# Twenty of a transformer's modulation vectors, made in another stage, by VectorE, with their weights on POOL's queue

## The chip, the cores and the metric

The kernel runs on one core of one Trainium2 chip. The metric is the device time of one launch in microseconds. The core has TensorE (PE) for matmuls, VectorE (DVE), ScalarE (ACT) and GpSimd (POOL), and SyncE (SP), which here only issues DMAs. Each engine runs its own instructions in order and waits on semaphores for the others. DMAs are issued by SP, ACT and POOL, each on a queue of its own, and run on the same 16 DMA engines. TensorE's clock has two levels, 2.4 GHz (granted clock 1.0) and 1.2 GHz (0.5).

## The reference, cut to what matters

Two blocks run one after the other on 256 tokens of width 1024, all in float32. The first has two layers and also carries 256 context tokens; the second has one layer. Every layer begins with modulation vectors: a matrix product of one row, silu(c), with a weight matrix of 1024 x 6144 (24 MB), plus a bias. Cut into pieces of 512 columns that is twelve vectors of 2 MB of weights each.

```python
def _modulation(cvec, w_mod, b_mod):
    m = jax.nn.silu(cvec) @ w_mod + b_mod
    return jnp.split(m[:, None, :], 6, axis=-1)

for l in range(DEPTH):                       # DEPTH = 2
    m_x = _modulation(c, w_mod[l], b_mod[l])
    m_c = _modulation(c_ctx[None, :], w_mod[l], b_mod[l])
    h = _modulate(x, norm1_g[l], m_x[0], m_x[1])
    ...                                      # token mix: attention, Fourier, pooling, gates
    x = x + m_x[2] * mix_x
    h2 = _modulate(x, norm2_g[l], m_x[3], m_x[4])
    x = x + m_x[5] * _peer(h2, ...)          # 128 experts a token, gathered row by row
# second block, one layer
mod = jax.nn.silu(c) @ ada_w[l] + ada_b[l]   # shift1, scale1, gate1, shift2, scale2, gate2
```

`_peer` fetches 128 rows of 4 KB from each of two tables for each of its tokens; with 128 tokens side by side in the partitions, one step of the kernel is one gathered row for each of 128 tokens, 512 KB from either table.

In the second layer (l = 1) the context tokens get no update, so of its vectors 4 to 11 only the row of `c` is needed; vectors 0 to 3 are needed for both.

## The kernel before, in words

The program is written as stages, generators that yield after each unit of work. Every engine walks the same `main` (class `Walk` and its subclasses `Vector`, `Tensor`, `Scalar`, `Pool`, `Sync`) and issues only its own instructions. `run` walks one stage. `weave(front, back, rate)` walks two at once: after each step of the front stage, `rate` units are owed to the back stage (at most 8 are kept), a unit costs 1 or what `at` says, and `("after", s)` holds the back stage until step s of the front. So the order on every engine is fixed in the text; nothing is decided at run time. `fence` makes VectorE and ScalarE wait for each other, and TensorE for both.

The stages in order of time:

1. the first layer's modulation and mix (to about 590 us);
2. gather 1: four tiles of 128 tokens, steps 0 to 529 (`gather`, L2420 for POOL's fetches, L681 for VectorE's dots and sums, L1339 for TensorE's). Woven into it are the context's mix, and then `x_mix`: the second layer's twelve modulation vectors (`modvec(1, ...)` at cost 3.5, rate 1.15), its first norm, projections and gates;
3. the second layer's mix, from about 2394 to 2590 us, by `run` alone, one stage after the other: `modulate` (4 steps), `tok_major` (2), `qkv` for two tiles (6), `attend` (82), `gate_first` (8), `project` (4). `attend` goes head by head, five steps to each: scores on TensorE, their maximum on VectorE, exp on ScalarE, transposes of the head before on TensorE, their copy on VectorE (even heads) or ScalarE (odd ones), and the product with the values on TensorE;
4. gather 2: two tiles, steps 0 to 273, with the rest of the queries, the second block's twelve vectors (`modvec(2, ...)`, about steps 124 to 140), SP's loads of the second block's rows (`second_mu`), a hold at step 148, and then the second block's norm and its z blocks;
5. the second block's recurrence and attention, no DMAs to speak of; `close`, `project`;
6. gather 3: two tiles, steps 0 to 273, with queries alone woven in.

`modvec` makes one vector so: SP loads the bias and 2 MB of weights into one of the weight buffers (runs of 2 KB), TensorE multiplies 8 x (128 x 512) with 2 columns of silu(c) (1 for the second block), VectorE adds the bias (2x512 or 1x512), and ScalarE stores the result to `mod_scratch` in HBM, from where later stages fetch it as a row.

A gather step: POOL fetches a row of `down` (4 buffers), VectorE multiplies it with the token's row and sums (128x1024), 18 steps later POOL fetches the row of `up` (4 buffers), TensorE adds one half of it to PSUM through a scaled identity matrix, and VectorE the other (128x512). POOL waits for the buffers to be free.

Weight buffers: three of 2 MB; the third lies where the gathers keep their row buffers, so in gathers only two are used. PSUM has eight banks, handed out by rings.

Of the kernel before, what the change touches and what calls it, by code (L numbers as in the profile page):

```python
# [22 lines left out]
def const_tables():  # L23
# [39 lines left out]
    for q in range(4):  # L63
# [14 lines left out]
         "attend": [3, 4, 5, 6], "prep": [3, 4, 5], "step": [0, 1, 2]}  # L78
# [53 lines left out]
class Walk:  # L132
# [3 lines left out]
    def __init__(self, e, K):  # L136
        self.e, self.K, self.S = e, K, K.S
        self.got, self.put, self.known, self.latest, self.before = {}, {}, {}, None, None
        self.uses = [0] * 8
        self.rings = {k: Ring(v) for k, v in RINGS.items()}  # L140
        self.ring = self.rings["wide"]
        self.slots = {k: Ring(v) for k, v in SLOTS.items()}
        self.slot = self.slots["three"]
        self.wuse, self.wfull = [0] * 3, [0] * 3
        self.rows, self.units = 0, 0
        self.base, self.shared = 0, 0

# [143 lines left out]
    def modvec(self, l, at, js):  # L291
        yield from self.units_of(len(js))

# [107 lines left out]
    def store(self):  # L401
        pass

    def main(self):
# [25 lines left out]
        T0 = BG + 9216  # L430
# [61 lines left out]
        def x_mix():  # L492
            yield from self.at(3.5, self.modvec(1, T0, range(12)))
# [36 lines left out]
        self.run(self.modulate(1, A["norm1_g"][1], 0, 1, HTx))  # L530
        self.fence()
        self.run(self.tok_major(1, 256, 160, lambda i: K.H2[:, 2 + i, 256:416], (HTx,)))
        self.fence()
        self.small_weights(1)
        tm = temps(area((BG, BG + 2048), (L1E, NB)))
        for t in (2, 3):
            self.run(self.qkv(1, t, zrow(t), tm, None, KTx, VVx))
        self.small_done()
        self.fence()
        self.run(self.attend(4, att_bufs(area((BG, BG + 2048), (L1E, NB))), QT, [(KTc, VVc), (KTx, VVx)], AT))  # L540
        self.fence()
        self.run(self.gate_first(1, MX, ga, area((L1E, NB))(256), AT))
        self.fence()
        self.run(self.project(1, 0, MX, area((L1E, NB))(512)))
# [12 lines left out]
        def queries_then_second(queries):  # L557
            yield from queries
            yield from self.peer_topk(1, 1, pt, QA)
            self.fence()  # L560
            self.second_keys()
            yield from self.modvec(2, K.H2R + 2048, range(12))
            self.fence()
# [37 lines left out]
        self.fence()  # L601
        self.run(self.close())
        self.fence()
        self.run(self.project(2, 0, K.HT2, area((BG, NB))(512)))
# [58 lines left out]
class Vector(Walk):  # L663
# [39 lines left out]
    def begin(self):  # L703
        K, S = self.K, self.S
        self.e.memset(K.token_v, 0.0).then_inc(*self.inc(S.vec))
        self.wait_ge(*self.next(S.const_in, 32))
        self.wait_ge(*self.next(S.silu_sig))
        self.tt(K.svb, K.svb, K.cv, M, inc=self.inc(S.silu))
        self.wait_ge(*self.next(S.x_in, 16 * 7))

    def modvec(self, l, at, js):
        K, S = self.K, self.S
        m = 2 if l < 2 else 1
        for j in js:
# [10 lines left out]
            yield  # L725

# [607 lines left out]
class Tensor(Walk):  # L1334
# [36 lines left out]

    def modulate(self, l, g, i0, who, HT):
# [580 lines left out]
class Scalar(Walk):  # L1953
# [55 lines left out]

    def norm_scale(self, x, o, junk):  # L2010
# [379 lines left out]
class Pool(Walk):  # L2390

    def gather(self, tiles, tables, gelu, rows):
# [257 lines left out]
def semaphores(nc, ctx):  # L2650
# [5 lines left out]
    S.const_in, S.silu_sig, S.silu, S.x_in = one("const_in"), one("silu_sig"), one("silu"), one("x_in")  # L2656
    S.bias_in, S.mod_out = several("bias_in", 2), several("mod_out", 2)
# [92 lines left out]
```

## Time and profile before

| | |
|---|---|
| median of 3 runs | 5065.44 us (5054.91 to 5072.1) |
| profiled execution, device time | 5034.84 us |
| its span, first to last instruction | 5032.3 us |
| PE busy | 3640.1 us (72%) |
| VectorE busy | 2661.7 us (53%) |
| ScalarE busy | 805.9 us (16%) |
| POOL busy | 1956.1 us (39%) |
| mean granted TensorE clock | 0.823 |
| DMA | 1331.26 MB, mean 265 GB/s |

How to read the profile: its page cuts the span into 40 slices of 126 us, with one digit for each engine's busy share in tenths. A digit averages over stages that are bound by different things, so stages are read by windows of time. A row of a group of instructions has its line, engine, operation, what it writes and reads, count, then busy time and mean duration, then the idle time of the engine just before them and what ended it. DMAs are listed with the time from issue to landing. POOL's indirect DMAs count as busy POOL time; a plain DMA on SP or ACT doesn't.

### The profile page before, as it was taken

What the parts mean: (1) busy time and instruction counts of PE and PEld (TensorE: products, weight loads), DVE (VectorE), ACT (ScalarE), POOL (GpSimd) and SP (SyncE); (2) the same over time, 40 slices, a digit from 0 to 9 for tenths busy, and PEclk for the clock granted to TensorE, in tenths of its full rate; (3) what the DMA queues carried; (4) which work ended last, traced back from release to release, by engine and by line L of the source; (5) the groups of instructions that cost most, each with busy time, mean ns of one, the idle gap of its engine ahead of it and who ended that gap; (6) DMA issues with size and microseconds to landing.
All of it is one profiled execution on the core that took longest, in us unless ns stands there. A gap on an engine that the chain in (4) does not pass through costs nothing. (4 is left out here: it accounts for less than half of the span.)

```text
span 5032.3 us, 35037 instructions
## 1 busy us (share of the span) xinstructions
PE 3640.1 (72%) x10558; PEld 1824.6 (36%) x10558; DVE 2661.7 (53%) x5605; ACT 805.9 (16%) x1936; POOL 1956.1 (39%) x2052
## 2 busy tenths in 40 slices
PE   4779587887676586776676768576678885687676
PEld 1348342454332112541453222221356653432111
DVE  1211468455689745556226762666353322667676
ACT  1111111211111102211211110111131100111111
POOL 0000166544466544546005752565000000466775
PEclk8869789998876697887578999777779986899757
DMA  5135499999999998999228998999300002799999
GB/s 195 62 95 134 158 357 332 348 341 327 355 384 363 333 393 303 321 332 372 87 82 323 402 361 304 384 394 354 115 1 1 1 1 84 283 379 368 402 405 349
DMA packets 488488, 1331.26 MB, mean 265 GB/s; under 512 B 39928, under 2 KB 139512, under 8 KB 487792
## 3 DMA queue, kind: packets, MB, share of 16 engines
q0 software_dynamic: 294912, 1073.87, 56.2%
q1 hardware_dynamic: 186376, 229.29, 13.7%
q10 hardware_dynamic: 7016, 25.88, 1.5%
q8 instruction: 87, 1.43, 0.1%
q14 instruction: 97, 0.79, 0.0%
HBM read 1327.72 MB, written 1.17 MB: 264 GB/s over the span
## 5 line engine op out<-in xcount | busy, mean ns | idle before, releaser
L1339 PE MATMUL ps<-arena 128*128 128x256 f32 (+12 forms) x9980 | 3527.4, 506 | 1084.9 <-DMA arena<-in_peer_up,arena 349.2
L1339 PEld LDWEIGHTS ps<-arena 128*128 128x128 f32 (+5 forms) x9980 | 1729.8, 201 | 2826.9 <-issue 1463.3
L681 DVE SCALAR_TENSOR_TENSOR arena<-arena,ps 128x1024 f32<-128x1024 f32 x1024 | 1243.4, 1217 | 412.8 <-DMA arena<-in_peer_down,arena 236.9
L2420 POOL DMA_INDIRECT arena<-in_peer_down,arena x768 | 740.3, 964 | 1538.0 <-DVE arena L685 852.6
L2420 POOL DMA_INDIRECT arena<-in_peer_up,arena x768 | 729.9, 950 | 506.4 <-PE ps L1339 308.4
L1958 ACT ACTIVATE arena<-arena 128x128 f32<-128x128 f32 (+5 forms) x1251 | 445.7, 385 | 2269.8 <-PE ps L1339 910.0
L2420 POOL DMA_INDIRECT arena<-in_peer_u,arena x256 | 241.6, 944 | 892.8 <-DVE arena L685 801.0
L681 DVE SCALAR_TENSOR_TENSOR ps<-arena,ps 128x512 f32<-128x512 f32 x635 | 478.6, 754 | 109.5 <-DMA arena<-in_peer_up,arena 77.4
L668 DVE TENSOR_TENSOR arena<-ps,arena 128x512 f32<-128x512 f32 (+3 forms) x198 | 135.5, 684 | 697.3 <-PE ps L1339 664.9
L1958 ACT ACTIVATE arena<-ps 128x512 f32<-128x512 f32 (+3 forms) x345 | 175.1, 508 | 1158.8 <-PE ps L1339 875.1
L1345 PE MATMUL ps<-arena 128*128 128x128 f32 (+2 forms) x578 | 133.6, 380 | 301.3 <-DVE arena L668 238.6
L668 DVE TENSOR_TENSOR arena<-arena,ps 128x256 f32<-128x256 f32 (+2 forms) x136 | 74.4, 547 | 442.5 <-PE ps L1339 432.8
L2420 POOL DMA_INDIRECT arena<-in_peer_v,arena x256 | 244.1, 954 | 127.1 <-PE ps L1339 80.1
L668 DVE TENSOR_TENSOR arena<-arena 128x512 f32<-128x512 f32 (+8 forms) x416 | 257.2, 618 | 57.7 <-ACT arena L1958 38.9
L1345 PEld LDWEIGHTS ps<-arena 128*128 128x128 f32 (+2 forms) x578 | 98.2, 191 | 374.0 <-issue 165.0
L1958 ACT ACTIVATE arena<-ps,arena 128x256 f32<-128x256 f32 (+2 forms) x140 | 71.2, 509 | 664.1 <-PE ps L1339 439.0
L1958 ACT ACT_TABLE_LOAD x86 | 110.3, 1283 | 120.7 <-DVE arena L676 61.6
L685 DVE COPY arena<-ps 128x512 f32<-128x512 f32 (+4 forms) x65 | 39.0, 600 | 149.0 <-PE ps L1339 140.2
L689 DVE TENSOR_REDUCE arena<-ps 128x1 f32<-128x512 f32 (+2 forms) x50 | 30.3, 606 | 155.2 <-PE ps L1339 155.1
L681 DVE SCALAR_TENSOR_TENSOR arena<-arena 128x1024 f32<-128x1024 f32 (+5 forms) x71 | 54.1, 762 | 85.3 <-DMA arena<-mod_scratch 82.3
L947 DVE MAX8 arena<-ps 128x8 f32<-128x128 f32 x128 | 28.6, 286 | 108.9 <-PE ps L1339 106.8
L681 DVE DVE_READ_ACCUMULATOR arena<-arena,ps 128x1 f32 x1024 | 84.6, 83 | 0.0
(31 smaller groups left out, 467.8 us busy)
## 6 DMA issues: line engine op xcount, KB each, us to landing
arena<-in_w_mod SPq DMA_DIRECT2D x24, 2048.0 KB, 12.9
arena<-in_w_in SPq DMA_DIRECT2D x72, 512.0 KB, 11.1
arena<-in_w_in SPq DMA_DIRECT2D x14, 2048.0 KB, 16.0
arena<-in_w_pq SPq DMA_DIRECT2D x12, 2048.0 KB, 10.4
arena<-in_ada_w SPq DMA_DIRECT2D x12, 2048.0 KB, 14.4
arena<-in_w_out SPq DMA_DIRECT2D x8, 2048.0 KB, 9.6
arena<-mod_scratch ACTq DMA_DIRECT2D x30, 512.0 KB, 7.4
arena<-in_peer_down,arena POOLq DMA_INDIRECT x768, 6.8
```

What stands on the lines that cost most here:

```text
L668: self.e.tensor_tensor(o, a, b, op).then_inc(*(inc or self.inc(self.S.vec)))
L681: self.e.scalar_tensor_tensor(o, a, s, b, op0, op1, accum_out=accum).then_inc(*(inc or self.inc(self.S.vec)))
L685: self.e.tensor_copy(o, a).then_inc(*(inc or self.inc(self.S.vec)))
L689: self.e.tensor_reduce(o, a, AX, op).then_inc(*(inc or self.inc(self.S.vec)))
L947: e.max(v[j][:, 0:8], src[j]).then_inc(*self.inc(S.vec))
L1339: return self.e.matmul(o, l, r, start=start, stop=stop)
L1345: ins = self.e.transpose(o, x, self.K.ident)
L1958: self.e.activation(o, i, f, bias=bias, scale=scale, accum_out=accum).then_inc(*(inc or self.inc(self.S.act)))
L2420: self.e.indirect_dma_start(out=o, out_offset=None, in_=table, in_offset=bass.IndirectOffsetOnAxis(ap=idx.bitcast(U32), axis=0)).then_inc( ...
```

## The change

Twelve vectors in `x_mix` become four, and `modvec(2, ...)` leaves gather 2. The other eight of the second layer and the twelve of the second block are made by a new stage `modsum`, woven into the second layer's mix at rate 0.85. For each vector and each half of its weights (1 MB), POOL issues a plain DMA; VectorE multiplies four blocks of 128x512 by a column of silu(c) and adds them up in SBUF (128x512); TensorE sums the 128 partitions of the result by one matmul with a column of ones; VectorE adds the bias, SP is not involved, and ScalarE stores the vector. Both halves of the third weight buffer serve as half buffers, the sums are double, the bias buffer is single. Around it: the mix works with six PSUM banks in place of eight and two weight buffers in place of three, a memset writes the column of ones, and `close` uses six banks.

```diff
@@ main
-            yield from self.at(3.5, self.modvec(1, T0, range(12)))
+            yield from self.at(3.5, self.modvec(1, T0, range(4)))
...
-        self.run(self.modulate(1, A["norm1_g"][1], 0, 1, HTx))
...
+        def x_second():
+            yield from self.modulate(1, A["norm1_g"][1], 0, 1, HTx)
...
+        vectors = [(1, j) for j in range(4, 12)] + [(2, j) for j in range(12)]
+        self.weave(x_second(), self.modsum(K.H2R, vectors), 0.85, rings=("most", "few"), slots=("two", "third"))
...
-            yield from self.modvec(2, K.H2R + 2048, range(12))
-            self.fence()
...
+        self.ring = self.rings["most"]
         self.run(self.close())
@@ Vector
+        def part(n, half):
+            l, j = vectors[n]
+            c = 0 if l < 2 else 2
+            self.halves_in += 1
+            self.wait_ge(S.sums_in[half], 16 * ((self.halves_in + 1) // 2))
+            w = K.wbuf[2][:, 2048 * half:2048 * half + 2048].rearrange("p (k n) -> p k n", n=512)
+            for k in range(4):
+                col = K.svb[:, 4 * half + k, c:c + 1]
+                if half == 0 and k == 0:
+                    self.ts(acc[n % 2], w[:, k, :], col, None, M, None)
+                else:
+                    self.stt(acc[n % 2], w[:, k, :], col, acc[n % 2], M, AD, inc=self.inc(S.acc_made) if half and k == 3 else None)
+            self.mark(("sums", self.halves_in))
+
+        def finish(n):
+            b = made[n]
+            self.wait_ge(*self.full(b))
+            self.wait_ge(*self.next(S.sum_bias, 16))
...
+            self.tt(md, b.ap[0:1, :], bias, AD, inc=self.drain(b))
+            self.mark(("sum bias", n))
+
+        for n in range(len(vectors)):
+            part(n, 0)
+            yield
+            if n:
+                made.append(self.bank())
+                yield
+            part(n, 1)
+            yield
+            if n:
+                finish(n - 1)
+                yield
...
@@ Tensor
+            self.mm(b.ap[0:1, :], K.small[:, 57:58], K.arena[:, at + 1024 + 512 * (n % 2):at + 1536 + 512 * (n % 2)], True, True).then_inc(*self.fill(b))
...
@@ Pool
+        self.settled()
+        for n, (l, j) in enumerate(vectors):
...
+            for half in range(2):
+                self.halves_in += 1
+                if self.halves_in > 2:
+                    self.wait_ge(*K.marks["sums", self.halves_in - 2])
+                self.e.dma_start(K.wbuf[2][:, 2048 * half:2048 * half + 2048].rearrange("p (k n) -> p k n", n=512),
+                                 rows[:, 4 * half:4 * half + 4, :]).then_inc(S.sums_in[half], 16)
+            if n:
+                self.wait_ge(*K.marks["sum bias", n - 1])
+            self.e.dma_start(K.arena[0:1, at:at + 512], biases[0, cs].partition_broadcast(1)).then_inc(S.sum_bias, 16)
+            yield from self.units_of(4 if n else 2)
+        yield from self.units_of(4)
```

## Rows read from the trace of the kernel before

**Rows 1.** The page: DMA's busy tenths in 40 slices of 126 us, and GB/s.

```profile
DMA  5135499999999998999228998999300002799999
GB/s 195 62 95 134 158 357 332 348 341 327 355 384 363 333 393 303 321 332 372 87 82 323 402 361 304 384 394 354 115 1 1 1 1 84 283 379 368 402 405 349
```

**Rows 2.** Windows of gather steps: 352-384, 480-512, gather 2's 112-144, gather 3's 112-144.

```profile
core 0: us, PE busy (x) PEld busy (x) DVE busy (x) ACT busy (x) POOL busy (x), PEclk, DMA share, GB/s
1760.40:1900.00 139.60, 111.76 (x225) 23.21 (x224) 64.49 (x109) 13.86 (x39) 58.69 (x63) 0.94 1.02 393
2275.50:2357.50 82.00, 57.48 (x66) 14.40 (x65) 63.72 (x99) 12.64 (x34) 57.99 (x62) 0.66 1.02 407
2943.60:3140.70 197.10, 151.31 (x321) 38.01 (x320) 61.91 (x98) 16.61 (x41) 66.73 (x65) 0.93 0.86 312
4604.60:4701.50 96.90, 64.60 (x129) 22.39 (x128) 62.29 (x114) 16.76 (x39) 61.53 (x64) 0.95 0.90 351
```

**Rows 3.** VectorE's dots, one a step, in the first two of these windows.

```profile
L681 DVE SCALAR_TENSOR_TENSOR arena<-arena,ps 128x1024 f32<-128x1024 f32 x33 | 39.6, 1201 | 0.9 <-ACT ps L1958 0.9
...
L681 DVE SCALAR_TENSOR_TENSOR arena<-arena,ps 128x1024 f32<-128x1024 f32 x32 | 39.1, 1222 | 16.8 <-DMA arena<-in_peer_down,arena 16.8
```

**Rows 4.** Windows of the second layer's mix: norm to qkv, attend, project.

```profile
2394.00:2443.60 49.60, 20.78 (x74) 13.65 (x74) 13.50 (x29) 11.43 (x27) 0.00 (x0) 0.60 0.50 178
2443.60:2543.00 99.40, 76.82 (x264) 61.54 (x264) 20.85 (x45) 19.84 (x44) 0.00 (x0) 0.50 0.06 22
...
2559.50:2589.50 30.00, 27.79 (x64) 12.02 (x64) 5.95 (x11) 0.20 (x1) 0.00 (x0) 1.00 0.26 88
```

**Rows 5.** Waits in attend: who waited for whom, us in total, times, longest.

```profile
DVE arena L689 <- PE ps L1339: 64.6, 16, 5.4
ACT arena L1958 <- DVE arena L674: 61.5, 14, 5.8
```

**Rows 6.** Timeline of VectorE in attend: start us, us, instruction [idle before].

```profile
2461.11 0.69 DVE L689 TENSOR_REDUCE arena<-ps 128x1 f32<-128x512 f32 x1 [5.37 <-PE ps L1339]
2461.83 0.15 DVE L674 TENSOR_SCALAR arena<-arena 128x1 f32<-128x1 f32 x1
2462.09 0.69 DVE L685 COPY arena<-ps 128x512 f32<-128x512 f32 x1
2466.65 0.69 DVE L689 TENSOR_REDUCE arena<-ps 128x1 f32<-128x512 f32 x1 [3.87 <-PE ps L1339]
```

**Rows 7.** Timeline of SP's queue in gather 2, behind the last vector's weights.

```profile
3127.65 0.36 SPq L2516 DMA_DIRECT2D arena<-in_mu_prev  x1
...
3133.32 16.36 SPq L2432 DMA_DIRECT2D arena<-in_w_in  x2
```

**Rows 8.** Groups of VectorE by form, whole run.

```profile
L668 DVE TENSOR_TENSOR arena<-ps,arena 1x512 f32<-1x512 f32 x12 | 8.1, 679 | 123.2 <-PE ps L1339 123.2
L681 DVE SCALAR_TENSOR_TENSOR arena<-arena 128x512 f32<-128x512 f32 x10 | 6.9, 694 | 0.3
```

**Rows 9.** Timeline of POOL in gather 1: two DMAs, one behind the other.

```profile
2118.31 0.94 POOL L2420 DMA_INDIRECT arena<-in_peer_up,arena  x1 [16.38 <-PE ps L1339]
2119.55 0.94 POOL L2420 DMA_INDIRECT arena<-in_peer_down,arena  x1 [0.30 <-issue]
```

**Rows 10.** One indirect load of 512 KB (983.7 us): ns, and us to landing.

```profile
L2420 POOL DMA_INDIRECT arena<-in_peer_down,arena x1: 936/936/936, 983.7 to 983.7; - x1
...
DMA to landing us min/median/max: 4.2/4.2/4.2
```

**Rows 11.** SP's four loads in_w_mod (2 MB, 200-290 us), three in_w_in (512 KB, 393-400).

```profile
DMA to landing us min/median/max: 8.3/8.5/10.1
...
DMA to landing us min/median/max: 4.0/5.4/6.6
```

**Rows 12.** Timeline in gather 1: a two-input VectorE instruction, POOL's DMA beside it.

```profile
805.48 2.29 DVE L668 TENSOR_TENSOR arena<-arena 128x2048 f32<-128x2048 f32 x1
805.63 2.95 POOL L2420 DMA_INDIRECT arena<-in_peer_down,arena  x1 [0.30 <-issue]
```

More of the change, by code:

```diff
@@ L146, in __init__ @@
         self.base, self.shared = 0, 0
+        self.halves_in = 0
     def wait_ge(self, sem, value):
@@ L705, in begin @@
         self.e.memset(K.token_v, 0.0).then_inc(*self.inc(S.vec))
+        self.memset(K.small[:, 57:58], 1.0)
         self.wait_ge(*self.next(S.const_in, 32))
@@ L725, in modvec, with modsum @@
             yield
+    def modsum(self, at, vectors):
+        K, S = self.K, self.S
+        bias, md = K.arena[0:1, at:at + 512], K.arena[0:1, at + 512:at + 1024]
+        acc = [K.arena[:, at + 1024 + 512 * a:at + 1536 + 512 * a] for a in range(2)]
+        made = []
+        def part(n, half):
[15 more added lines that the diff above has]
+            self.wait_ge(*self.next(S.sum_bias, 16))
+            for i in range(2):
+                self.wait_ge(S.mod_out[i], self.got.get(S.mod_out[i].name, 0))
+            self.got[S.mod_out[n % 2].name] += 16
+            self.tt(md, b.ap[0:1, :], bias, AD, inc=self.drain(b))
[11 more added lines that the diff above has]
+                yield
+        made.append(self.bank())
+        yield
+        yield
+        finish(n)
+        yield
+        yield
+        for i in range(2):
+            self.wait_ge(S.mod_out[i], self.got[S.mod_out[i].name])
     def norm_scale(self, o, w):
@@ L1370, in modvec, with modsum, total @@
             yield
+    def modsum(self, at, vectors):
+        K, S = self.K, self.S
+        def total(n):
+            b = self.bank()
+            self.wait_ge(*self.vacant(b))
+            self.wait_ge(*self.next(S.acc_made))
+            self.mm(b.ap[0:1, :], K.small[:, 57:58], K.arena[:, at + 1024 + 512 * (n % 2):at + 1536 + 512 * (n % 2)], True, True).then_inc(*self.fill(b))
+        for n in range(len(vectors)):
+            yield
+            if n:
+                total(n - 1)
+                yield
+            yield
+            if n:
+                yield
+        total(n)
+        yield
+        yield
+        yield
+        yield
     def modulate(self, l, g, i0, who, HT):
@@ L2008, in modvec, with modsum, store @@
             yield
+    def modsum(self, at, vectors):
+        K, S = self.K, self.S
+        def store(n, b):
+            l, j = vectors[n]
+            self.wait_ge(*self.drained(b))
+            latest = self.latest
+            self.e.dma_start(K.modd[2 * l:2 * l + 1, 512 * j:512 * j + 512], K.arena[0:1, at + 512:at + 1024]).then_inc(*self.inc(S.mod_out[n % 2], 16))
+            self.latest = latest
+        for n in range(len(vectors)):
+            yield
+            if n:
+                b = self.bank()
+                yield
+            yield
+            if n:
+                store(n - 1, b)
+                yield
+        b = self.bank()
+        yield
+        yield
+        store(n, b)
+        yield
+        yield
     def norm_scale(self, x, o, junk):
```

41 lines of the change are left out of this document (26 added, 15 removed).

## The prediction

> **What bounds the kernel now.** I read the page's slices first, then the windows by stage, then the waits inside the one stage that receives the new work. The slices [rows 1] show three kinds of stage. In the gathers the DMA engines are full (DMA digit 9, 320 to 400 GB/s); in two short mixes before the gathers they are almost idle (the dip at slices 19 and 20, 87 and 82 GB/s, is the second layer's mix); in the recurrence they move nothing. The change takes weight loads out of two full stretches and puts them into that dip, so it asks two questions: what a vector costs where it is, and whether the dip is a stage with room or a chain with gaps.
>
> In the two full stretches TensorE and the DMA engines share the cost [rows 2]: where the second layer's modulation is made the DMA share is 1.02 and 393 GB/s; where the second block's is made it is 0.86 but TensorE is busy 151.3 of 197.1 us. Steps of the gather run at 2.56 us each with nothing beside them (32 dots of 128x1024 in 82.0 us), at 4.36 us in the first stretch (32 in 139.6) [rows 2, 3], and at 6.2 us in the second (32 in 197.1, steps 112 to 144) [rows 2].
>
> The mix is a latency chain. Its attention takes 99.4 us in which VectorE is busy 20.85 us and TensorE 76.8, at a granted clock of 0.50, the lower level of 1.2 GHz [rows 4]; VectorE waits 64.6 us for TensorE's scores in 16 waits and ScalarE 61.5 us for VectorE's row maxima [rows 5]. A head takes 5.5 to 6 us (5.54 from reduce to reduce in [rows 6]): a reduce and a small scale on VectorE every head, a copy every other one [rows 6]. Idle VectorE time is plentiful (78 us), but the new work needs 20 vectors x 8 sums.
>
> **What goes: eight vectors out of the first gather.** I walked the order that `weave` gives. Before, twelve vectors at cost 3.5 and rate 1.15 take gather steps 350 to 383; after, four of them take 350 to 359 and everything behind moves 24 steps earlier, past no hold (276 is long past), so 24.3 steps at 4.36 us become 24.3 at 2.56 us [rows 2, 3]: 24.3 x 1.80 = **44 us**. The start-up of the stretch stays, as four vectors stay. Spreading the whole excess over steps 336 to 384 (214.4 us against about 129) gives 7.1 us a vector, 57 us; I keep 40 to 57.
>
> **What goes: twelve vectors out of the second gather.** The last gather of the kernel is the same loop without them. Its steps 112 to 144 take 96.9 us where the second gather's take 197.1 us [rows 2]: 100 us. But some 13 us of the 197.1 lie after the vectors, when SyncE issues the second block's rows and first z weights (3127.65 on) [rows 7]; those remain. So 87, rounded to **88 us**, range 80 to 100. After the change the hold at step 148 meets 8 owed units instead of 7, so the norm and two z blocks come in one burst: a few us, inside that range. Sum of the gains: 132 us.
>
> **What comes: one round of the new sum.** A vector is eight 128x512 multiply-adds with both tensors in SBUF; such an instruction takes 694 ns [rows 8], its pitch behind the previous one is some 0.73 us, so a half costs 2.92 us, a vector 5.84, plus a bias add of 679 ns [rows 8] (0.72 with its pitch). The eight matmuls with 2 or 1 columns become one; it waits for a sum that was ready long before.
>
> What decides is the order on POOL's queue. For vector n it issues half 0, half 1, then waits for the bias add of n-1 before it reloads the single bias buffer; behind that wait are both halves of n+1. VectorE makes the bias add of n-1 after part(n, 1). So from the third vector on, the weights of n+1 are asked for only when both halves of n are used up: two half buffers, no prefetch. A round is therefore
>
> - the wait for POOL to wake, 0.15 us, and the bias DMA ahead, 1.24 us: POOL's two DMAs in rows 9 start 1.24 us apart;
> - half 0 from issue to landing. An indirect load of 512 KB with nothing else moving lands in 4.2 us [rows 10]. The 2 MB of a vector, same 2 KB runs, on SyncE's queue land in 8.3 to 8.5, three 512 KB loads on it in 4.0, 5.4 and 6.6 [rows 11]; from 4.0 to 8.4 for 1.5 MB is 2.9 us a MB, so half 0 needs 4.2 + 1.5, say 5.8 us. Half 1 lands 3 us behind, under part(n, 0);
> - 2.92 + 2.92 + 0.72 us of VectorE;
> - the attention's own VectorE work outside the wait: 0.85 us a head and 0.72 every other one, some of it in the wait, and what TensorE keeps VectorE waiting: 1.3 us;
> - semaphores 0.3 us.
>
> Sum: 1.39 + 5.8 + 6.56 + 1.3 + 0.3 = **15.35 us**. While VectorE stands at a half that isn't there, the row maxima are queued behind it, and ScalarE and TensorE wait for those; the round is on the path.
>
> No row shows a plain DMA on POOL's queue. From below: the bias costs nothing, the attention hides whole: 0.15 + 5.8 + 6.56 + 0.7 = 13.2. From above: half a MB in 2 KB runs is four times the descriptors of one gather, and if POOL's 0.94 us [rows 9] went by their number a half would take 3.75 us to issue: 15.35 + 2.8, and a little for half 1, 19. I take 15.35, since the rows give no growth of POOL's time with bytes and the 4.2 us already hold its 0.94.
>
> The Trainium skill ("DMA: Bandwidth & Descriptors", Anatomy of one DMA — SWDGE (gpsimd) path) gives 2.0 us plus bytes over 436 GB/s for such a DMA. That would be an estimate of 4.4 us for half 0 where my rows make 5.8; the sum below would be 24 us less.
>
> **The sum for the mix.** At rate 0.85 the 82 units run from step 2 to step 97 of the mix's 106. Steps 1 to 12 (49.6 us [rows 4]) take ten units: six parts, two bias adds, one exposed load; 19 us of sums in a chain with 36 us of idle VectorE, half of it hidden, plus 3 us of the load: +13 (5 to 25). Steps 13 to 94, the attention, take units 11 to 78, which is vectors 3 to 19: 17 rounds x 15.35 = 261 us in place of 99.4: **+162 us**. TensorE's clock there is already at its lower level [rows 4], so it can't fall. The last units and the wait for the two last stores: +3. Free: the ring of six banks, the weight slots (the second half of w_out now loads after `gate_first`, 8.3 to 8.5 us by rows 11, under the first half's two outputs of 6.9 us each in [rows 4]'s last window), the memset and `close` on six banks. Sum +178 us.
>
> Net: +178 - 132 = **+46 us**. The profiled execution spans 5032.3 us and took 5034.8; so 5078 by its span. The median of the three runs shown is 5065.44, 0.6% above it; on that the forecast is 5111 us.
>
> **The rivals.**
> (a) *The weights come in time.* If POOL ran a vector ahead, a round would be the larger of the sums with the attention, about 8.3 us, and 5.8 + 2.9 + 0.3 = 9.0 for one half buffer: 17 x 9.0 - 99.4 = +54, +70 with the ends, -132: -62, **5003 us**, faster. It decides from a round of 12.7 us downwards, where 17 rounds cost what the gathers give back. For it: VectorE's 78 idle us and 22 GB/s in the attention [rows 4]. Against it: the order of POOL's waits. 12%.
> (b) *A short round and larger gains.* 13.2 us and 57 + 95: 224 - 99 + 13 + 3 - 152 = -11, **5054 us**, about no change. 16%.
> (c) *POOL issues slowly.* 19 us a round: 323 - 99 + 16 - 132 = +108, **5173 us**. For it a row of the trace: beside a two-input TENSOR_TENSOR of 2.29 us a POOL DMA takes 2.95 us instead of 0.94 [rows 12], and the new sums are two-input instructions. Most issues, though, fall when VectorE stands waiting for that very load. 18%. The Trainium skill says the same of the port that VectorE and GpSimd share ("SBUF — State Buffer", SBUF: two separate sides): the one that comes second waits until the other's instruction ends. The trace agrees in the row just named.
> (d) *The vectors weren't what slowed the gathers*, so that the stretches stay long. Against it: the same loop without them is 100 us shorter. 2%, about 5200.
>
> **How the numbers follow.** My forecast, a round of 14 to 17 us, has 52%: 5088 to 5139 by the rounds alone, some 15 us more to either side by the gains. What this kernel's measurement can tell from no change is about 0.3%, 15 us. Slower by more than that: 52 less 2 at the forecast's lower edge, (c) 18 and (d) 2, together 70%. Within it: those 2 and 9 of (b)'s 16, together 11%. Faster: (a)'s 12 and the other 7 of (b), together 19%. The range leaves (a) outside with 12%, and with 8% the upper part of (c) and (d): 5035 to 5175.
>
> **What would show it.** The attention's stretch grows from 99 us to some 260, with VectorE's idle time ended by DMA arena<-in_w_mod and arena<-in_ada_w, one wait of 5 to 7 us in each round at the first instruction of a half 0 and almost none at half 1; POOL's weight issues come in pairs about 15 us apart, right behind a bias add. The first gather's stretch of modulation shrinks to four vectors, and the second gather's steps 112 to 144 take about 110 us. The forecast is wrong if the pairs are under 12.7 us apart, or if POOL's DMAs take much more than 1 us each.

## The result, and the profile after

The changed kernel takes 5117.47 us (5086.57 to 5129.53, 10 runs) where the kernel before takes 5066.4 us (5036.41 to 5075.56, 10 runs, same chip): a ratio of 1.0102, 95% interval 1.0075 to 1.0129. The change makes it slower, by some 50 us; 5111 was forecast.

The profiled execution spans 5079.6 us, 47.3 us more than before's. New line numbers: L1401 is TensorE's matmul (L1339 before), L691 VectorE's two-input multiply-add (L681), L684 its one-input one (L674), L678 its two-tensor one (L668), L699 the row maxima (L689), L695 the copies (L685), L2043 ScalarE's (L1958), L2515 and L2519 POOL's weight and bias DMAs.

The page's slices after, which answer to [rows 1]: the dip (slices 19 to 21) is three slices long, and holds 133 to 149 GB/s in place of 87 and 82.

```profile
DMA  5134499999999989897433999899400002799999
GB/s 193 61 94 133 169 353 337 353 342 329 356 393 361 337 299 341 299 404 268 149 133 136 325 405 390 323 396 392 159 1 1 1 1 83 255 379 383 390 409 350
```

The mix after in three windows, cut at VectorE's fences: the first steps up to the end of `qkv`, the attention's stage, and the rest up to gather 2's first dot.

```profile
core 0: us, PE busy (x) PEld busy (x) DVE busy (x) ACT busy (x) POOL busy (x), PEclk, DMA share, GB/s
2353.10:2419.20 66.10, 23.59 (x76) 14.20 (x77) 32.07 (x55) 10.27 (x25) 5.79 (x8) 0.62 0.56 198
2419.20:2682.30 263.10, 99.05 (x300) 54.59 (x298) 130.22 (x200) 20.45 (x45) 35.19 (x52) 0.57 0.40 144
2682.30:2794.05 111.75, 82.84 (x292) 58.03 (x292) 35.42 (x106) 14.86 (x29) 3.84 (x4) 0.84 0.38 137
```

The attention's stage before, between the same fences, is the stretch that [rows 4] show, to within 3 us at either end:

```profile
2441.40:2541.20 99.80, 77.26 (x268) 61.90 (x266) 20.79 (x46) 20.52 (x45) 0.00 (x0) 0.50 0.06 22
```

Three more windows after: inside the attention from its first row maximum to its last, and steps 112 to 144 of gather 2 and of gather 3, which answer to [rows 2].

```profile
2432.80:2662.50 229.70, 84.10 (x262) 47.39 (x262) 117.86 (x178) 17.73 (x39) 30.59 (x45) 0.57 0.39 138
...
3087.30:3197.60 110.30, 72.09 (x129) 24.29 (x128) 55.44 (x84) 16.63 (x40) 65.80 (x64) 0.89 1.01 388
4653.50:4750.00 96.50, 64.81 (x129) 22.77 (x129) 62.31 (x113) 16.86 (x39) 62.68 (x65) 0.93 0.91 351
```

Set beside the kernel before, stage by stage, from the starts of the same instructions in both traces:

| stage | before, us | after, us | difference | forecast |
|---|---|---|---|---|
| start to the end of gather 1 | 2394.1 | 2353.1 | -41.0 | -44 |
| second layer's mix, to gather 2's first dot | 257.5 | 440.9 | +183.4 | +178 |
| its parts (first steps; attention; the rest) | 47.3; 99.8; 110.4 | 66.1; 263.1; 111.8 | +18.8; +163.3; +1.4 | +13; +162; +3 |
| gather 2, first to last dot | 830.6 | 746.9 | -83.7 | -88 |
| recurrence, to gather 3's first dot | 827.9 | 819.2 | -8.7 | 0 |
| gather 3 | 722.2 | 719.5 | -2.7 | 0 |

The waits after, from the first row maximum to the last (who waited for whom, us in total, times, longest):

```profile
POOL arena L2519 <- DVE arena L678: 197.9, 15, 17.4
...
PE ps L1401 <- DVE arena L695: 85.6, 7, 22.9
...
DVE arena L684 <- DMA arena<-in_ada_w: 68.3, 11, 7.6
...
PE ps L1401 <- DVE arena L691: 39.2, 6, 8.6
...
DVE arena L684 <- DMA arena<-in_w_mod: 24.4, 4, 6.8
```

Read the first row with the two of L684. POOL stands 197.9 of 229.7 us at the bias DMA, which waits for VectorE's bias add; VectorE stands 92.7 us, 15 times, once a round, at the first instruction of a half 0, which waits for weights. In [rows 5] VectorE's idle time ended at TensorE's scores; now TensorE waits 85.6 us for VectorE's copies, which are queued behind that load. It also comes to the matmul with the column of ones before the sum is ready, and stands there 39.2 us in six waits for the multiply-adds; the prediction had the sum ready long before. Little hangs on it here: VectorE's row maxima wait only 8.9 us for TensorE in this window.

One round in the timeline after (start us, us, instruction, idle before):

```profile
2468.32 0.68 DVE L678 TENSOR_TENSOR arena<-ps,arena 1x512 f32<-1x512 f32 x1
...
2469.11 0.69 DVE L699 TENSOR_REDUCE arena<-ps 128x1 f32<-128x512 f32 x1
2469.30 0.52 POOL L2519 DMA_DIRECT2D arena<-in_b_mod  x1 [11.74 <-DVE arena L678]
2469.82 1.52 POOL L2515 DMA_DIRECT2D arena<-in_w_mod  x2
...
2475.40 0.49 DVE L684 TENSOR_SCALAR arena<-arena 128x512 f32<-128x512 f32 x1 [5.42 <-DMA arena<-in_w_mod]
2475.92 2.33 DVE L691 SCALAR_TENSOR_TENSOR arena<-arena 128x512 f32<-128x512 f32 x3
2478.35 0.69 DVE L695 COPY arena<-ps 128x512 f32<-128x512 f32 x1
2479.10 3.06 PEld L1401 LDWEIGHTS ps<-arena 128*128 128x128 f32 x12 [10.68 <-DVE arena L695]
...
2479.15 3.12 DVE L691 SCALAR_TENSOR_TENSOR arena<-arena 128x512 f32<-128x512 f32 x4
2482.40 0.68 DVE L678 TENSOR_TENSOR arena<-ps,arena 1x512 f32<-1x512 f32 x1
```

From bias add to bias add it is a ring: the add ends at 2469.00, POOL wakes 0.30 us later, the bias DMA takes 0.52, half 0 is used 5.58 us after its issue, the two halves with the copy between them take 7.00, the next add 0.68: 14.08 us. POOL's queue gives the rounds, each a bias and a pair of weight DMAs; from 2454.77 to the fifteenth bias behind it (2678.56) the mean is 14.9 us. Over all 17 rounds of the attention's stage, from the bias add at 2418.57 to the one at 2677.59, it is 15.2 us, as the first two take 19.4 and 15.8:

```profile
2454.77 0.52 POOL L2519 DMA_DIRECT2D arena<-in_b_mod  x1 [13.79 <-DVE arena L678]
...
2496.83 0.53 POOL L2519 DMA_DIRECT2D arena<-in_b_mod  x1 [11.41 <-DVE arena L678]
2497.34 1.54 POOL L2515 DMA_DIRECT2D arena<-in_ada_w  x2
2511.08 0.53 POOL L2519 DMA_DIRECT2D arena<-in_ada_b  x1 [12.20 <-DVE arena L678]
```

The weight DMAs (1 MB each) between the first and the last row maximum, by their line:

```profile
DMA to landing us min/median/max: 5.6/6.7/8.2
```

### The profile page after: what moved, and what is told of

It is laid out like the page before. It is cut to its first block, busy times and chain, and to the rows that moved or that the text cites. A ratio compares the mean times of both kernels' runs of the same rounds, so it can differ in the third digit from the quotient of the medians.

```text
span 5079.6 us, 34703 instructions
## 1 busy us (share of the span) xinstructions
PE 3550.8 (70%) x10278; PEld 1802.4 (35%) x10278; DVE 2783.1 (55%) x5765; ACT 811.0 (16%) x1937; POOL 1998.2 (39%) x2112
## 3 DMA queue, kind: packets, MB, share of 16 engines
q8 instruction: 85, 1.39, 0.1%
## 4 chain that ended last, share of the span: by engine, by line
PE 22%; DMA 19%; DVE 10%; POOL 6%; issue 5%; ACT 2%; SPq 1%; DVEq 0%; ACTq 0%; POOLq 0%
PE ps L1401 22%; DMA arena<-in_peer_up,arena 7%; POOL arena L2551 6%; DMA arena<-in_peer_v,arena 5%; DVE arena L691 4%; DVE arena L678 3%; DMA arena<-in_peer_down,arena 2%; DMA arena<-in_w_mod 1%; DMA arena<-in_ada_w 1%; DMA arena<-in_peer_u,arena 1%; ACT arena L2043 1%; DMA arena<-in_w_oc 1%; SPq L2563 1%; DMA arena<-mod_scratch 1%; PE ps L1407 1%
## 5 line engine op out<-in xcount | busy, mean ns | idle before, releaser
L1401 PE MATMUL ps<-arena 128*128 128x256 f32 (+11 forms) x9700 | 3439.4, 507 | 1205.9 <-DMA arena<-in_peer_up,arena 366.6
L1401 PEld LDWEIGHTS ps<-arena 128*128 128x128 f32 (+5 forms) x9700 | 1710.5, 205 | 2875.6 <-issue 1428.1
L691 DVE SCALAR_TENSOR_TENSOR arena<-arena,ps 128x1024 f32<-128x1024 f32 x1024 | 1244.6, 1218 | 464.4 <-DMA arena<-in_peer_down,arena 287.1
L2043 ACT ACTIVATE arena<-arena 128x128 f32<-128x128 f32 (+5 forms) x1250 | 448.3, 385 | 2167.3 <-PE ps L1401 1012.8
L691 DVE SCALAR_TENSOR_TENSOR ps<-arena,ps 128x512 f32<-128x512 f32 x635 | 478.8, 754 | 117.8 <-DMA arena<-in_peer_up,arena 84.5
L678 DVE TENSOR_TENSOR arena<-ps,arena 128x512 f32<-128x512 f32 (+3 forms) x198 | 135.5, 684 | 515.7 <-PE ps L1401 481.1
L2043 ACT ACTIVATE arena<-ps 128x512 f32<-128x512 f32 (+3 forms) x345 | 174.8, 507 | 1161.9 <-PE ps L1401 859.1
L678 DVE TENSOR_TENSOR arena<-arena,ps 128x256 f32<-128x256 f32 (+2 forms) x136 | 74.4, 547 | 468.9 <-PE ps L1401 460.9
L678 DVE TENSOR_TENSOR arena<-arena 128x512 f32<-128x512 f32 (+8 forms) x416 | 257.3, 619 | 38.9 <-ACT arena L2043 20.0
L691 DVE SCALAR_TENSOR_TENSOR arena<-arena 128x512 f32<-128x512 f32 (+4 forms) x211 | 159.4, 755 | 88.0 <-DMA arena<-mod_scratch 77.8
L2043 ACT ACTIVATE arena<-ps,arena 128x256 f32<-128x256 f32 (+2 forms) x140 | 71.1, 508 | 797.5 <-PE ps L1401 443.0
L695 DVE COPY arena<-ps 128x512 f32<-128x512 f32 (+4 forms) x65 | 39.0, 600 | 145.8 <-PE ps L1401 139.0
L684 DVE TENSOR_SCALAR arena<-arena 128x1 f32<-128x1 f32 (+7 forms) x138 | 33.2, 240 | 119.3 <-DMA arena<-in_ada_w 74.7
L691 DVE DVE_READ_ACCUMULATOR arena<-arena,ps 128x1 f32 x1024 | 85.1, 83 | 0.0
## 6 DMA issues: line engine op xcount, KB each, us to landing
arena<-in_w_in SPq DMA_DIRECT2D x72, 512.0 KB, 10.9
```

The lines of the kernel that those rows point to most:

```text
L678: self.e.tensor_tensor(o, a, b, op).then_inc(*(inc or self.inc(self.S.vec)))
L684: self.e.tensor_scalar(o, a, s1, None, op0).then_inc(*(inc or self.inc(self.S.vec)))
L691: self.e.scalar_tensor_tensor(o, a, s, b, op0, op1, accum_out=accum).then_inc(*(inc or self.inc(self.S.vec)))
L695: self.e.tensor_copy(o, a).then_inc(*(inc or self.inc(self.S.vec)))
L1401: return self.e.matmul(o, l, r, start=start, stop=stop)
L2043: self.e.activation(o, i, f, bias=bias, scale=scale, accum_out=accum).then_inc(*(inc or self.inc(self.S.act)))
```

## The experiments

The theory is the prediction's: the wait for VectorE's bias add on POOL's queue keeps the next vector's weights from being asked for, so every round pays a landing, and the row maxima stand behind it. The rivals: that the sums themselves are too much for VectorE at this density; that bytes or POOL's issuing set the round; that the banks and weight buffers which the mix gives up are what it misses. Ratios are to the kernel before, run on the same chip in the same job.

| kernel | us (runs) | ratio, 95% interval | mix, us |
|---|---|---|---|
| changed kernel | 5117.47 (10) | 1.0102 (1.0075 to 1.0129) | 440.9 |
| e7_wait_kept | 5101.75 (7) | 1.0092 (1.0062 to 1.0122) | 431.3 |
| e3_half_bytes | 5082.74 (10) | 1.0045 (1.0020 to 1.0070) | 407.1 |
| e8_twelve_no_prefetch | 5043.05 (10) | 0.9977 (0.9951 to 1.0004) | 334.3 |
| e4_later_and_spread | 5025.42 (7) | 0.9926 (0.9896 to 0.9956) | 349.0 |
| e1_bias_later | 5017.75 (8) | 0.9919 (0.9893 to 0.9945) | 342.3 |
| e9_sixteen | 5012.33 (10) | 0.9903 (0.9873 to 0.9932) | 317.6 |
| e5_only_twelve | 5001.35 (6) | 0.9893 (0.9856 to 0.9930) | 284.8 |
| e6_half_the_sums | 4973.49 (4) | 0.9849 (0.9808 to 0.9890) | 308.3 |
| e2_no_sums | 4919.11 (4) | 0.9726 (0.9682 to 0.9770) | 258.0 |

**The order on POOL's queue.** The bias DMA of vector n-1 goes behind the two half loads of vector n, so that the wait that it needs stands behind them too.

```diff
             for half in range(2):
                 ...
-            if n:
-                self.wait_ge(*K.marks["sum bias", n - 1])
-            self.e.dma_start(K.arena[0:1, at:at + 512], biases[0, cs].partition_broadcast(1)).then_inc(S.sum_bias, 16)
+            if n:
+                self.bias_row(at, vectors, n - 1)
...
+        self.bias_row(at, vectors, n)
+    def bias_row(self, at, vectors, n):
...
+        if n:
+            self.wait_ge(*K.marks["sum bias", n - 1])
+        self.e.dma_start(K.arena[0:1, at:at + 512], biases[0, 512 * j:512 * j + 512].partition_broadcast(1)).then_inc(S.sum_bias, 16)
```

> The changed kernel with one thing different: POOL issues the bias of vector n-1 behind the two half loads of vector n (and waits there for the bias add of n-2), so that no half load stands behind a bias add and both halves of the next vector can be under way while VectorE sums. Theory (the round of about 15 us is the lack of prefetch): a round becomes 5.8 + 2.9 + some 0.7 for one half buffer, about 9.4 us; 17 rounds give back 17 x 5.5 = 94 us, so about 5023 us, ratio to before 0.992; VectorE's waits for in_w_mod and in_ada_w (110 us) nearly vanish. Rival (VectorE's sums woven into the attention set the round, and the load waits only fill what would be TensorE waits): 0 to 20 us back, 5100 or more. A second rival, that POOL's issues beside two-input VectorE instructions are held up: POOL's DMAs take visibly more than the 0.77 us they take in the changed kernel, and a round stays above 11 us, 5050 or more.

It takes 5017.75 us, faster than the kernel before by 0.8%, and its mix is 98.6 us shorter than the changed kernel's. The theory had the time right (5023 expected). POOL's queue in it, where every weight DMA now waits for the multiply-adds that free its own half:

```profile
2441.54 0.78 POOL L2515 DMA_DIRECT2D arena<-in_w_mod  x1 [3.42 <-DVE arena L691]
2445.79 0.76 POOL L2515 DMA_DIRECT2D arena<-in_w_mod  x1 [3.48 <-DVE arena L691]
2446.60 0.53 POOL L2529 DMA_DIRECT2D arena<-in_b_mod  x1
2450.55 0.78 POOL L2515 DMA_DIRECT2D arena<-in_ada_w  x1 [3.42 <-DVE arena L691]
```

A round is 9.01 us here (2441.54 to 2450.55), about what rival (a) had priced, and some 9.8 in the mean, as some rounds take 10 to 13. What the loads still cost, by their line: 15.3 us of waits in 13 places, where the changed kernel has 92.7 in 15.

```profile
who waited for it (us, times):
  DVE arena L691: 7.8, 9
  DVE arena L684: 7.5, 4
...
DMA to landing us min/median/max: 5.4/5.6/10.0
```

**The same edit with the wait kept.** To show that it was the wait and not the place of the bias DMA, this kernel has e1's order with the wait for the add of n-2 ahead of the half loads of n.

```diff
         for n, (l, j) in enumerate(vectors):
...
+            if n > 1:
+                self.wait_ge(*K.marks["sum bias", n - 2])
             for half in range(2):
```

> The kernel of the first experiment with POOL's wait put back: before the half loads of vector n it waits for the bias add of n-2, as in the changed kernel, but the bias DMA itself stays behind the half loads. Theory (the wait for the bias add is what stops the prefetch, not the small DMA in front on the queue): only the 0.52 us of the bias issue is saved in 17 to 18 rounds, about 9 us, so 5108 us, ratio 1.008. Rival (the bias DMA ahead of the weights, or the order on the queue as such, costs the time): near the first experiment, 5020 us, ratio 0.992.

The ratio is back at 1.0092 and the mix at 431.3 us. One wait, 4.5 us a vector (431.3 - 342.3 = 89 over 20), turns the sign. POOL's queue in it shows pairs again, 12.9 and 13.6 us apart:

```profile
2473.21 1.52 POOL L2517 DMA_DIRECT2D arena<-in_w_mod  x2 [11.78 <-DVE arena L678]
2474.72 0.53 POOL L2531 DMA_DIRECT2D arena<-in_b_mod  x1
2486.14 1.52 POOL L2517 DMA_DIRECT2D arena<-in_ada_w  x2 [10.88 <-DVE arena L678]
```

**No sums at all.** The changed kernel with the stage left out; six banks, two weight buffers and the shorter gathers stay. The twenty vectors are not made, and the stages that need them read the first layer's.

```diff
-        self.weave(x_second(), self.modsum(K.H2R, vectors), 0.85, rings=("most", "few"), slots=("two", "third"))
+        self.weave(x_second(), iter(()), 0.85, rings=("most", "few"), slots=("two", "third"))
...
     def take_mod(self, l, who, i):
+        if l == 2 or (l == 1 and i > 1):
+            l = 0
```

> The changed kernel without the new stage: the twenty vectors are not made at all (the rows that need them are read from the first layer's vectors, same size and queue), everything else as changed. Theory by the prediction's terms, as the traces gave them: 41 us from gather 1 and 84 us from gather 2 stay gained, the mix returns to its time before (257 us from gather 1's end to gather 2's start, from 441), so about 5066 - 41 - 84 - 10 = 4931 us, ratio 0.973. Rival (part of the cost of the new kernel is not the sums but six banks, two weight buffers or the burst at the hold): the mix stays 10 us or more above 257, 4945 or more.

4919.11 us, and the mix is 258.0 us long, 0.5 more than before:

```profile
2351.00:2609.00 258.00, 180.10 (x626) 133.12 (x626) 69.06 (x177) 45.57 (x98) 3.74 (x4) 0.66 0.26 94
```

So the whole 183 us in the mix come with the new stage: six banks and two weight buffers by themselves cost nothing that shows. The gathers give back 126 us by this trace (the first one ends 43 us earlier, the second is 83 shorter). The medians differ by 146; the other 20 us are in no stage of the trace, and stay open.

**Half the bytes.** The changed kernel with half loads of 512 KB; VectorE multiplies each of the two blocks that are loaded twice, so it has as many instructions as before.

```diff
-                    self.ts(acc[n % 2], w[:, k, :], col, None, M, None)
+                    self.ts(acc[n % 2], w[:, k % 2, :], col, None, M, None)
...
-                    self.stt(acc[n % 2], w[:, k, :], col, acc[n % 2], M, AD, inc=self.inc(S.acc_made) if half and k == 3 else None)
+                    self.stt(acc[n % 2], w[:, k % 2, :], col, acc[n % 2], M, AD, inc=self.inc(S.acc_made) if half and k == 3 else None)
...
-                self.e.dma_start(K.wbuf[2][:, 2048 * half:2048 * half + 2048].rearrange("p (k n) -> p k n", n=512),
-                                 rows[:, 4 * half:4 * half + 4, :]).then_inc(S.sums_in[half], 16)
+                self.e.dma_start(K.wbuf[2][:, 2048 * half:2048 * half + 1024].rearrange("p (k n) -> p k n", n=512),
+                                 rows[:, 4 * half:4 * half + 2, :]).then_inc(S.sums_in[half], 16)
```

> The changed kernel with half the bytes in each half load (512 KB instead of 1 MB; VectorE multiplies the two blocks that are loaded twice each, the same number of instructions), so the vectors' values are wrong. Theory (the load lies bare in every round): half a MB at 2.9 us a MB is 1.5 us a round, 17 to 18 rounds, so 26 us less than the changed kernel, about 5091, ratio 1.005; VectorE's waits for the loads fall from 110 to about 84 us. Rival (VectorE and the attention set the round): within 5 us of the changed kernel.

5082.74 us, ratio 1.0045, as the theory said; the mix is 33.8 us shorter (1.7 us a vector), VectorE's waits for the loads are 68.3 us in place of 92.7, and the landing is

```profile
DMA to landing us min/median/max: 4.0/4.5/5.0
```

in place of 5.6/6.7/8.2. Here half the bytes take a third off the landing, and most of it stays: a landing that stands on the path is cheaper hidden than halved.

**Half the sums.** e1 with four of VectorE's eight instructions a vector left out.

```diff
-            for k in range(4):
+            for k in (0, 3):
```

> The kernel of the first experiment with two of the four multiply-adds of each half left out (four instructions a vector instead of eight), so the vectors' values are wrong; loads and all else as there. Theory (without the load waits VectorE's own time sets the round, at 0.78 us an instruction): 20 x 4 x 0.78 = 62 us less than the first experiment, 4956 us, ratio 0.979; mix 280 us. Rival (the loads of 1 MB set it, 5.6 us from issue to landing and then 1.6 of sums and 0.7 between): a round falls from 9.1 to 7.9 us only, 20 to 25 us less, about 4995, ratio 0.987, and VectorE waits for the loads again.

4973.49 us. The mix is 34.0 us shorter than e1's, for 80 instructions of 0.752 us (60 us of VectorE less), so a little over half of what is taken off VectorE comes off the mix; the measured ratio of 0.9849 lies between the two expectations, nearer the rival's 0.987 than the theory's 0.979, which lies outside its interval. So VectorE's time alone doesn't set a round. The load waits come back: 36.7 us in 20 places from the first row maximum to the last, where e1 has 15.3.

**Fewer vectors.** e1's order, the twelve of the second block alone in the mix at rate 0.5; the second layer's twelve stay in gather 1.

```diff
-            yield from self.at(3.5, self.modvec(1, T0, range(4)))
+            yield from self.at(3.5, self.modvec(1, T0, range(12)))
...
-        vectors = [(1, j) for j in range(4, 12)] + [(2, j) for j in range(12)]
-        self.weave(x_second(), self.modsum(K.H2R, vectors), 0.85, rings=("most", "few"), slots=("two", "third"))
+        vectors = [(2, j) for j in range(12)]
+        self.weave(x_second(), self.modsum(K.H2R, vectors), 0.5, rings=("most", "few"), slots=("two", "third"))
```

> The kernel of the first experiment (bias behind the half loads) with the second block's twelve vectors alone made in the mix, at rate 0.5, and all twelve of the second layer left to TensorE in gather 1 as before. Theory (in the mix a vector costs the same whatever their number: 85 us for 20 in the first experiment, 4.2 each; in gather 2 it gives back 84 / 12 = 7.0): mix 257 + 51 = 308 us, gather 2 84 us shorter, so 5066 - 33 = 5033 us, ratio 0.993. Rival (at a little over half the density the sums find VectorE's idle time, 2.5 us a vector): mix 288, 5012 us, ratio 0.989.

5001.35 us, 0.9893: the lowest of the complete kernels, where the rival had it. Its mix:

```profile
2399.30:2684.10 284.80, 182.23 (x650) 120.37 (x650) 146.31 (x285) 45.58 (x98) 28.53 (x40) 0.74 0.50 174
```

Twelve vectors cost the mix 27.3 us, 2.3 each, where they give gather 2 back 80 in this trace and 84 in the changed kernel's. In e1 the other eight cost 57.5 us more, 7.2 each, and gather 1 gets 5.1 each for them (41 us in the changed kernel's trace, 50 in e1's): at that density a vector is paid nearly in full.

**Sixteen.** e1's order, with the second layer's vectors 8 to 11 beside the twelve, at rate 0.67.

```diff
-            yield from self.at(3.5, self.modvec(1, T0, range(4)))
+            yield from self.at(3.5, self.modvec(1, T0, range(8)))
...
+        vectors = [(1, j) for j in range(8, 12)] + [(2, j) for j in range(12)]
+        self.weave(x_second(), self.modsum(K.H2R, vectors), 0.67, rings=("most", "few"), slots=("two", "third"))
```

> e1_bias_later with sixteen vectors in the mix (the second layer's 8 to 11 and the second block's twelve) at rate 0.67; eight of the second layer's vectors stay in gather 1. It stands between e5_only_twelve (12 vectors, mix 284.8 us, 2.3 us a vector) and e1_bias_later (20 vectors, mix 342.3 us). Theory: the cost grows with density, the first vectors go into idle time and the last ones are paid nearly in full; the mix takes about 307 us, gather 1 is 20 us shorter than in e5, and the time is e5's 5001 + 22 - 20 = 5003, ratio 0.989 to 0.990. Rival: every vector beyond twelve costs the same 57.5 / 8 = 7.2 us, the mix takes 284.8 + 29 = 314 us and the time is 5010, ratio 0.991. A mix of 325 us or more would say that the rate of the weave, not the number, sets the cost.

The mix takes 317.6 us: the four beyond twelve cost 8.2 us each (32.8), the four beyond sixteen 6.2 (24.7). That is nearer the rival's flat 7.2 (314 us) than the theory's growing cost (307), with the knee at or below twelve as far as three kernels with a trace each can show it. Number and rate change together in e5, e9 and e1, so these runs don't tell the two apart. Since a vector gives gather 1 about as much back as it costs here, e5, e9 and e1 lie within each other's intervals (0.9893, 0.9903, 0.9919), and which of the three is best is not settled.

**Twelve, in the change's own order.** e5's two edits of `main`, without e1's edit of the queue.

```diff
-            yield from self.at(3.5, self.modvec(1, T0, range(4)))
+            yield from self.at(3.5, self.modvec(1, T0, range(12)))
...
+        vectors = [(2, j) for j in range(12)]
+        self.weave(x_second(), self.modsum(K.H2R, vectors), 0.5, rings=("most", "few"), slots=("two", "third"))
```

> The changed kernel's order on POOL's queue (bias behind a wait for VectorE's last bias add, so no weights are asked for ahead), but with only the second block's twelve vectors in the mix, at rate 0.5; the second layer's twelve stay in gather 1. Against e5_only_twelve only the order on POOL's queue differs. Theory: a wait for weights that were asked for too late stands in front of the row maxima whatever the density; with twenty vectors it cost 431.3 - 342.3 = 89 us between e7_wait_kept and e1_bias_later, 4.5 us a vector; at lower density each exposed landing is paid in full, 5 to 6 us a vector, so the mix takes e5's 284.8 + 65, about 350 us, and the time is e5's 5001 + 65 = 5066, ratio 1.000 to 1.005. Rival: with 3 us of sums in every second or third step, VectorE's idle time of 78 us hides the landings too, the mix stays near 290 us and the ratio near 0.990; then it was the twenty, not the order, that cost.

The mix takes 334.3 us, 49.5 more than e5's, 4.1 a vector against the 4.5 of the twenty: three quarters of what the theory said (350), and 5043.05 us lies 23 below its 5066, the ratio 0.9977 below its 1.000 to 1.005, though the interval reaches 1.0004. The wait for weights is paid at low density nearly as at high:

```profile
DVE arena L684 <- DMA arena<-in_ada_w: 53.7, 10, 7.0
```

So order and density are two costs that add: no prefetch is 4 to 4.5 us a vector, and from the thirteenth vector on some 7 us come in each.

**Moving sums to the edges.** e1 with more sums in the mix's first steps and last part, fewer in its attention.

```diff
-        self.weave(x_second(), self.modsum(K.H2R, vectors), 0.85, rings=("most", "few"), slots=("two", "third"))
+        self.weave(x_second(), self.modsum(K.H2R, vectors), lambda s: 1.7 if s <= 12 else 0.6 if s <= 94 else 1.2, rings=("most", "few"), slots=("two", "third"))
```

> As the first, and in addition the rate of the weave is 1.7 units a step in steps 1 to 12, 0.6 in the attention (13 to 94), 1.2 from there on to the end of the projection, instead of 0.85 throughout. Theory (once the loads come in time a round costs what VectorE adds to the attention's chain, and gate_first and the projection, bound by TensorE, hide more of it): attention with 12 vectors instead of 17 at 9.4 us is about 113 us, 12 us more for the first steps, some 15 for the last: mix +40 over before instead of +183, about 4972 us, ratio 0.982. Rival (the first steps are a chain too, each sum put there is paid in full): +70, about 5002.

This theory failed: 0.9926 where 0.982 was expected. The first steps, the attention and the rest, in e4 and then in e1:

```profile
2349.80:2432.70 82.90, 29.73 (x84) 15.49 (x84) 47.79 (x76) 11.62 (x27) 12.09 (x17) 0.58 0.66 227
2432.70:2578.90 146.20, 89.92 (x289) 55.40 (x288) 101.08 (x159) 19.93 (x44) 25.53 (x37) 0.62 0.58 198
2578.90:2698.80 119.90, 87.24 (x294) 58.16 (x294) 48.96 (x124) 14.07 (x27) 7.71 (x10) 0.83 0.44 154
```

```profile
2343.90:2405.10 61.20, 22.86 (x78) 13.95 (x78) 32.27 (x55) 10.82 (x25) 7.33 (x10) 0.64 0.67 232
2405.10:2576.70 171.60, 94.13 (x297) 53.12 (x296) 130.16 (x198) 19.90 (x44) 33.95 (x50) 0.62 0.62 214
2576.70:2686.25 109.55, 82.03 (x292) 57.48 (x292) 35.44 (x106) 14.86 (x29) 3.83 (x4) 0.84 0.40 139
```

By the bias adds, five vectors leave the attention, two go to the first steps and three to the rest. The attention gets 25.4 us shorter, 5.1 a vector; the first steps get 21.7 longer, 10.9 a vector; the rest gets 10.4 longer, 3.5 a vector. I had taken the first steps for a stage with room; a vector there costs twice what it costs in the attention, and that uses up the gain. The rest of the mix does hide a part, as expected.

## Why the prediction was right

**What bounds the kernel, and where.** Right: the two full stretches gave their time back, and the dip was a chain with gaps rather than a free stage.

**Gather 1, -44 forecast, -41.0 measured** by the stage's end. In the seven traces with this same first gather the gain is 41 to 50 us, so the last digits of one trace say little. The steps with nothing beside them do begin earlier: by the starts of the dots, steps 448 to 480 take 81.6 us, 2.55 each, where they took 121.6.

**Gather 2, -88 forecast, -83.7 measured.** Steps 112 to 144 take 110.3 us, against the 110 written down; the 13 us of the second block's first loads did stay, and rival (d) is out with them.

**The round, 15.35 forecast, 15.2 measured** over the 17 rounds of the attention. Its mechanism was right in each step: POOL's bias DMA and weight pair right behind a bias add, a wait at half 0 in every round (92.7 us in 15 waits, 6.2 each; all but two between 5 and 7), almost none at half 1 (1.0 us in one). That the sum is so near is in part luck, as its terms were off by up to 0.8 us and cancel. In the means of the 17 rounds, POOL wakes after 0.29 us and the bias DMA takes 0.59 (0.52, but 1.57 once), together 0.88, where 1.39 and 0.3 for semaphores had been put: the 1.24 us for the bias came from the pitch of POOL's indirect DMAs [rows 9]. Half 0 is used 5.97 us after its issue, against 5.8. From there to the bias add, sums and attention take 7.70 us, against 5.84 + 1.3; the multiply-add takes 0.752 us and not 0.694 [rows 8], and the first of the eight is a one-input instruction of 0.49. The add is 0.68. The estimate of 4.4 us that the prediction set beside its own 5.8 lies below the shortest landing of a 1 MB load in these traces, 5.4 us.

**Where the 183 us fall.** As forecast: 17 bias adds lie in the attention's stage, which grows by 163.3 us against +162; what follows grows by 1.4 against +3. The first steps grow by 18.8 and not 13, though inside the 5 to 25 given; e4 shows the same from the other side, at 10.9 us a vector.

**Rival (a)** was a different program, and e1 is that program: 5017.75 us where (a) said 5003, and a steady round of 9.0 as it had. What (a) missed is that not every round is steady: the mean is 9.8, and e1's attention takes 171.6 us where 17 rounds of 9.0 make 153. Its bound of 12.7 us a round, below which the change pays, fits what was run: 15.2 us is slower by 1.0%, e3's 13.5 (the mean of its 17 rounds) by 0.45%, and 9.8 is faster. **Rival (b)**, with 13.2 us and larger gains, fails by both terms. **Rival (c)** fails by the rows of POOL: a weight DMA of 1 MB takes 748 to 792 ns in the attention, far below the 3.75 us of the bound from above. (Where that bound speaks of half a MB it means a half load, which is 1 MB in 512 runs of 2 KB.) In the changed kernel only one in 40 falls beside a multiply-add, as the prediction argued; in e1 seven do, the longest 0.79 us. The one that lies wholly inside them, on both engines of e1:

```profile
2469.54 4.76 DVE L691 SCALAR_TENSOR_TENSOR arena<-arena 128x512 f32<-128x512 f32 x6
...
2472.16 0.78 POOL L2515 DMA_DIRECT2D arena<-in_ada_w  x1 [6.37 <-DVE arena L691]
```

The Trainium skill's rule of the port that VectorE and GpSimd share ("SBUF — State Buffer", SBUF: two separate sides) has the second one wait until the other's instruction ends; for a VectorE instruction with two inputs in SBUF it says so only against a GpSimd one that reads SBUF. The prediction left that limit out. By the trace the indirect DMA, which reads its row numbers from the arena, took 2.95 us [rows 12], and this plain one, which names no such input, took 0.78: both fit the rule with its limit. That the reading of SBUF is what makes the difference was not tried by a run.

**The time.** Here luck has a part too. In the traces the three stages that the change touches sum to +58.7 us, where +46 was forecast: each came out 3 to 5 us to the slow side. The recurrence and gather 3, forecast at 0, gave back 11.4, so that the two spans differ by 47.3. The forecast added its +46 to the median of before, 5065.44; the measured medians differ by 51 us (5117.47 - 5066.4). Between 47 and 59 us, the traces can't say which is the change's own: the recurrence alone varies by more, as shown below.

## What to carry to other kernels

An engine that issues DMAs in order stops prefetching at the first wait for a late consumer, however small the transfer behind it: write the wait behind every load that doesn't need it. Before work is put into an idle engine's gaps, ask what is queued behind it there, and price a vector, a row or a tile at two densities: the first dozen cost 2.3 us each here and the next ones 6 to 8. A stage with idle engines and an idle DMA may still be a chain that pays for all that is put in front of its links.

## What was not expected of the hardware

The recurrence, between gather 2 and gather 3, is the same in all these kernels but for `close`, which has six banks in place of eight in every one but the kernel before, and takes 819 to 864 us in their traces, in step with TensorE's granted clock. Its windows in before, after, e1 and e4, one each:

```profile
3485.00:4310.00 825.00, 623.16 (x2839) 414.20 (x2838) 282.29 (x509) 139.19 (x272) 17.80 (x19) 0.82 0.14 48
```

```profile
3545.00:4360.00 815.00, 618.51 (x2838) 412.82 (x2836) 281.42 (x507) 138.37 (x270) 17.37 (x19) 0.83 0.14 48
```

```profile
3436.00:4288.00 852.00, 655.52 (x2839) 441.13 (x2838) 282.40 (x509) 139.06 (x272) 17.76 (x19) 0.79 0.13 46
```

```profile
3450.00:4314.00 864.00, 666.48 (x2841) 446.61 (x2840) 284.44 (x512) 139.70 (x274) 18.79 (x20) 0.78 0.13 46
```

VectorE's and ScalarE's busy time is the same in the four to about 1%; TensorE's grows by 48 us from 0.83 to 0.78, and the stage by 49. So up to 45 us between two of these executions is that stage's alone, as much as the whole change: here stages must be compared by the traces and times by medians. What decides the clock that this stage is granted stays open.

Second, POOL's time for a plain DMA hardly follows its size: 0.52 us for a row of 2 KB, 0.73 us for 512 KB (e3) and 0.77 us for 1 MB.
